# Post-norm tails worked by token halves over four weight slots

### What does this kernel compute?

```python
def rms_norm(x, g):
    y = x * lax.rsqrt(jnp.mean(x * x, axis=-1, keepdims=True) + NORM_EPS)
    return y * g
...
x = x + rms_norm(mixed, mix_post_g)              # mixed = [o_da, o_hg] @ w_out
h = rms_norm(x, cross_pre_g)
...
x = x + rms_norm(o @ w_co, cross_post_g)         # w_co: 512 x 2048
h = rms_norm(x, ffn_pre_g)
gate, up = jnp.split(h @ w_ffn_in, 2, axis=-1)
x = x + rms_norm((silu(gate) * up) @ w_ffn_out, ffn_post_g)
# second block: the same with w_out_2 and the second feed-forward layer
```

### Which lines change?

The tail worked by halves is four slots long in place of three; for `co3` it takes the groups `co2` and `co3` together, so both groups are multiplied for block 0 and then for block 1. The sum of the first three squares is made and scaled to a mean before the last square is known (`post_part`), and one operation finishes the mean (`post_mean`). ScalarE scales both the last and the third quarter of a block; VectorE scales and adds two quarters and only adds the third. In the feed-forward tails the last quarter's product with the gain goes to a buffer of its own (`LAST`) and no longer waits for the square. The cast of the slot after the tail moves from before half 0 to between the halves. In the diff, blank lines are left out; `through_halves` is changed for ScalarE and VectorE alike and shown once, and GpSimd's and the semaphores' declarations are left out where they only follow.

```diff
             return groups[name][-1]
+        def tail_of(name):
+            return [i for n in (("co2", "co3") if name == "co3" else (name,)) for i in groups[n]][-4:]
+        def head_of(name):
+            return [i for i in groups[name] if i not in tail_of(name)]
...
             free_of[f"{n}3", 0] = [(s_tmul, 8 * i + 7), (s_tmul, 8 * i + 8)]
+            if n == "co":
+                free_of["co2", 0] = [(s_tmul, 8 * i + 5), (s_tmul, 8 * i + 7)]
+                free_of["co3", 0] = [(s_tmul, 8 * i + 6), (s_tmul, 8 * i + 8)]
...
         SG, SU = [[U(k)[:, 0:1024], U(k)[:, 1024:2048]] for k in range(2)]
+        LAST = [SG[0][:, 512 * k:512 * k + 512] for k in range(2)]
...
             def by_token_halves(name, H, L):
-                banks, ids = unit[name, 0], groups[name]
-                head, tail = ids[:-3], ids[-3:]
                 k = 0
-                wait_unit(name)
-                for i in head:
+                if head_of(name):
+                    wait_unit(name)
+                for i in head_of(name):
                     wait_low(i)
                     hi, lo = parts(i)
                     for j in range(2):
                         for b in range(2):
-                            o, bs = PS[:, banks[b], :], slice(b * P, b * P + P)
+                            o, bs = PS[:, unit[name, 0][b], :], slice(b * P, b * P + P)
...
                 for b in range(2):
-                    o, bs = PS[:, banks[b], :], slice(b * P, b * P + P)
-                    for n, i in enumerate(tail):
+                    c, bs = k, slice(b * P, b * P + P)
+                    for n, i in enumerate(tail_of(name)):
+                        group = [x for x in groups if i in groups[x]][0]
+                        o = PS[:, unit[group, 0][b], :]
+                        if i == first(group):
+                            c = 0
+                            if b == 0:
+                                wait_unit(group)
                         wait_low(i)
                         hi, lo = parts(i)
                         for j in range(2):
-                            c = k + 2 * n + j
-                            end = j == 1 and i == tail[-1]
+                            end = j == 1 and i == last(group)
                             mm(o, L[:, c, bs], hi[:, j, :], c == 0, False)
                             mm(o, H[:, c, bs], lo[:, j, :], False, False)
                             t = mm(o, H[:, c, bs], hi[:, j, :], False, end)
+                            c += 1
                         if b:
                             t.then_inc(s_slot, 1)
-                    if b == 0:
-                        t.then_inc(s_half, 1)
+                        elif i == last(group):
+                            t.then_inc(s_half, 1)
...
             by_token("co1", BH, BL)
-            by_token("co2", BH, BL)
...
                         sides.behind(i)
-            def through_halves(name, count, half):
-                tail = groups[name][-3:]
-                for i in groups[name][:-3]:
+            def through_halves(name, half):
+                for i in head_of(name):
                     upto(i + LA)
                     sides.behind(i - 0.5)
                     sides.behind(i)
-                upto(tail[0] + LA)
-                g.wait_ge(s_half, count)
+                upto(tail_of(name)[-1])
                 half(0)
-                g.wait_ge(s_slot, tail[-1] + 1)
+                upto(tail_of(name)[-1] + 1)
...
                           pool_task(), gla_out_task(), row_task(4))
-            def post_norm(n, b, M, r):
+            def post_norm(n, b, third, last_quarter):
                 g.wait_ge(s_prs, 2 * n + b + 1)
-                m = M[:, b, 1536:2048]
-                act(m, m, scale=r).then_inc(s_psc, 1)
+                r = stat(f"post_scale{n}{b}", 1)
+                act(last_quarter, last_quarter, scale=r).then_inc(s_psc, 1)
+                act(third, third, scale=r).then_inc(s_pth, 1)
...
                 def half(b):
-                    square(b, 3, unit[f"{name}3", 0], 8 * i + 6 + b)
-                    g.wait_ge(s_tmul, 8 * i + 7 + b)
-                    post_norm(n, b, M23, stat(f"post_scale{n}{b}", 1))
-                through_halves(f"{name}3", halves, half)
+                    if name == "co":
+                        done = 8 * i + 4 + 2 * b
+                        if b:
+                            g.wait_ge(s_slot, last("co2") + 1)
+                        else:
+                            g.wait_ge(s_half, halves - 1)
+                        square(b, 2, unit["co2", 0], done)
+                    else:
+                        done = 8 * i + 5 + b
+                    if b:
+                        g.wait_ge(s_slot, last(f"{name}3") + 1)
+                    else:
+                        g.wait_ge(s_half, halves)
+                    square(b, 3, unit[f"{name}3", 0], done + 1)
+                    g.wait_ge(s_tmul, done + 2)
+                    post_norm(n, b, M23[:, b, 1024:1536], M23[:, b, 1536:2048])
+                through_halves(f"{name}3", half)
...
                             g.wait_ge(s_flast, 2 * f + k + 1)
-                            post_norm(n, k, M23, stat(f"post_scale{n}{k}", 1))
+                            g.wait_ge(s_fgain, 3 * f + 3)
+                            post_norm(n, k, M23[:, k, 1024:1536], LAST[k])
                         if p == 2 and c == 3:
-                            through_halves(f"{tag}o2_3", (3, 5)[f], half)
+                            through_halves(f"{tag}o2_3", half)
...
                           pool_task(), gla_out_task(), row_task(4))
+            def post_part(n, b, ssq):
+                part = stat(f"post_part{n}{b}", 1)
+                red(part, ssq[:, b, 0:3], ALU.add).then_inc(s_part, 1)
+                g.wait_ge(s_part, 4 * n + 2 * b + 1)
+                mean(part, part, D).then_inc(s_part, 1)
             def post_mean(n, b, ssq):
-                total = stat(f"post_sum{n}{b}", 1)
-                red(total, ssq[:, b, :], ALU.add).then_inc(s_pv, 1)
-                g.wait_ge(s_pv, 4 * n + 2 * b + 1)
-                mean(stat(f"post_mean{n}{b}", 1), total, D).then_inc(s_pv, 1)
+                g.wait_ge(s_part, 4 * n + 2 * b + 2)
+                stt(stat(f"post_mean{n}{b}", 1), ssq[:, b, 3:4], 1.0 / D, stat(f"post_part{n}{b}", 1),
+                    ALU.mult, ALU.add).then_inc(s_pv, 1)
             def post_add(n, b):
                 g.wait_ge(s_prs, 2 * n + b + 1)
-                for c in range(3):
+                for c in range(2):
                     x = X[:, b, 512 * c:512 * c + 512]
                     stt(x, M23[:, b, 512 * c:512 * c + 512], stat(f"post_scale{n}{b}", 1), x,
                         ALU.mult, ALU.add).then_inc(s_xv, 1)
+                x = X[:, b, 1024:1536]
+                g.wait_ge(s_pth, 2 * n + b + 1)
+                tt(x, M23[:, b, 1024:1536], x, ALU.add).then_inc(s_xv, 1)
...
                 def half(b):
-                    g.wait_ge(s_tsq, 8 * i + 7 + b)
-                    if b == 0:
-                        gain(0, 3, unit[f"{name}3", 0])
-                        g.wait_ge(s_tmul, 8 * i + 7)
+                    if name == "co":
+                        done = 8 * i + 4 + 2 * b
+                        g.wait_ge(s_tsq, done + 1)
+                        gain(b, 2, unit["co2", 0])
+                        post_part(n, b, ssq)
+                    else:
+                        done = 8 * i + 5 + b
+                        if b == 0:
+                            g.wait_ge(s_tsq, done + 1)
+                            post_part(n, 0, ssq)
+                            post_part(n, 1, ssq)
+                    g.wait_ge(s_tsq, done + 2)
                     post_mean(n, b, ssq)
-                    if b:
-                        gain(1, 3, unit[f"{name}3", 0])
+                    gain(b, 3, unit[f"{name}3", 0])
                     post_add(n, b)
-                through_halves(f"{name}3", halves, half)
+                through_halves(f"{name}3", half)
...
                         def half(k):
+                            if k:
+                                g.wait_ge(s_slot, last(f"{tag}o2_3") + 1)
+                            else:
+                                g.wait_ge(s_fsq, 8 * f + 6)
+                                post_part(n, 0, ssq)
+                                post_part(n, 1, ssq)
+                                g.wait_ge(s_half, (4, 6)[f])
                             add(k, unit[f"{tag}o2_3", 0])
+                            g.wait_ge(s_gb, (48, 80)[f])
+                            g.wait_ge(s_fadd, 8 * f + 7 + k)
+                            tt(LAST[k], M23[:, k, cs], GB[:, 0, cs], ALU.mult).then_inc(s_flast, 1)
                             g.wait_ge(s_fsq, 8 * f + 7 + k)
                             post_mean(n, k, ssq)
-                            g.wait_ge(s_gb, (48, 80)[f])
```

(26 more changed lines are left out.)

### What did one profiled run look like?

How to read it: one execution, slowest core, us unless ns; L and a number is a source line. 1 busy time by engine, 2 the same in 40 slices (tenths; PEclk the granted TensorE clock), 3 DMA queues, 4 the chain that set the end, 5 groups by cost and what they waited for, 6 DMA issues and landing times.

```text
span 2850.4 us, 37224 instructions
## 1 busy us (share of the span) xinstructions
PE 2814.0 (99%) x15204; PEld 2430.1 (85%) x15204; DVE 1762.5 (62%) x1974; ACT 1401.4 (49%) x1708; POOL 96.9 (3%) x71
## 2 busy tenths in 40 slices
PE   8999999999999999999999999999999999999998
PEld 7888888888888888887898888888888888888886
DVE  5778865665645655566677755666566655655555
ACT  6655454664444443445445545454454444444443
POOL 0000000110000000002001000000010000000001
PEclk9999999999999999999999999999999999999999
DMA  8555455556666666655555565665556666566655
GB/s 301 158 168 163 137 180 180 170 170 199 185 200 184 185 197 195 190 181 174 166 150 158 166 193 155 193 198 191 191 179 186 198 194 191 183 190 200 187 185 162
DMA packets 432090, 522.66 MB, mean 183 GB/s; under 512 B 18032, under 2 KB 346144, under 8 KB 431280
## 3 DMA queue, kind: packets, MB, share of 16 engines
q1 hardware_dynamic: 430304, 512.62, 57.9%
q0 software_dynamic: 1328, 7.42, 0.7%
q10 hardware_dynamic: 288, 0.24, 0.0%
HBM read 518.11 MB, written 2.11 MB: 183 GB/s over the span
## 4 chain that ended last, share of the span: by engine, by line
PE 93%; DVE 3%; DMA 2%; ACT 1%; issue 1%; POOL 0%; DVEq 0%; SPq 0%; ACTq 0%
PE PS L468 92%; DVE RL L1388 1%; DVE X L1394 1%; DMA RAW<-in_w_ffn_out 1%; PE PS L471 1%; DMA RAW<-in_w_in 1%; DVE AR L1388 0%; ACT RH L933 0%; ACT SP L933 0%; POOL ST L2007 0%; DVE A_HL L1394 0%; DMA AR<-in_x_turned 0%; DMA RAW<-in_w_cq 0%; ACT AR L933 0%; POOL RL L1984 0%
## 5 line engine op out<-in xcount | busy, mean ns | idle before, releaser
L1388 DVE TENSOR_TENSOR RL<-RAW,RH 128x1024 fp32r<-128x1024 f32 x955 | 1164.2, 1232 | 878.1 <-ACT RH L933 874.5
L933 ACT ACTIVATE RH<-RAW 128x1024 fp32r<-128x1024 f32 (+1 forms) x961 | 1004.7, 1057 | 958.8 <-PE PS L468 544.1
L468 PE MATMUL PS<-A_HL,RH 128*128 128x512 f32 (+1 forms) x3280 | 794.9, 393 | 8.7 <-ACT RH L933 7.8
L468 PEld LDWEIGHTS PS<-A_HL,RH 128*128 128x128 f32 (+1 forms) x3280 | 602.2, 189 | 128.7 <-issue 9.0
L468 PE MATMUL PS<-RH,A_HL 128*128 128x512 f32 x1728 | 537.7, 390 | 0.0
L468 PE MATMUL PS<-B_HL,RH 128*128 128x512 f32 x1856 | 444.3, 391 | 0.5 <-DVE B_HL L1394 0.5
L468 PE MATMUL PS<-A_HL,RL 128*128 128x256 f32 (+1 forms) x3280 | 437.9, 284 | 0.0
L468 PEld LDWEIGHTS PS<-A_HL,RL 128*128 128x128 f32 (+1 forms) x3280 | 422.3, 191 | 17.9 <-DVE RL L1388 0.6
L468 PEld LDWEIGHTS PS<-B_HL,RH 128*128 128x128 f32 x1856 | 340.9, 188 | 66.6 <-DVE B_HL L1394 0.7
L468 PEld LDWEIGHTS PS<-RH,A_HL 128*128 128x128 f32 x1728 | 324.4, 188 | 67.2 <-issue 0.2
L468 PE MATMUL PS<-RL,A_HL 128*128 128x512 f32 x864 | 336.1, 389 | 0.0
(11 more groups left out here) (108 smaller groups left out, 977.0 us busy)
## 6 DMA issues: line engine op xcount, KB each, us to landing
RAW<-in_w_in SPq DMA_DIRECT2D x288, 512.0 KB, 3.9
RAW<-in_w_ffn_in SPq DMA_DIRECT2D x176, 512.0 KB, 4.5
RAW<-in_w_ffn_out SPq DMA_DIRECT2D x88, 512.0 KB, 4.7
RAW<-in_w_ffn_gate SPq DMA_DIRECT2D x88, 512.0 KB, 4.3
RAW<-in_w_ffn_up SPq DMA_DIRECT2D x88, 512.0 KB, 4.6
RAW<-in_w_ffn_down SPq DMA_DIRECT2D x88, 512.0 KB, 4.7
RAW<-in_w_out SPq DMA_DIRECT2D x64, 512.0 KB, 4.6
RAW<-in_w_branch_b SPq DMA_DIRECT2D x32, 512.0 KB, 4.2
```

The source lines that it names most:

```text
L468: return g.matmul(o, l, r, start=start, stop=stop, skip_group_check=True)
L933: return g.activation(o, i, f, bias=bias, scale=scale, accum_out=accum)
L1388: return g.tensor_tensor(o, a, b, f)
```

### How long did it take before?

| | |
|---|---|
| median of three runs | 2852.41 us (2852.08 to 2854.41) |
| the profiled execution, its time and its span | 2852.19 us, 2850.4 us |
| granted TensorE clock, mean | 0.996 |
| TensorE (PE) busy | 2814.0 us, 99% |
| VectorE (DVE) busy | 1762.5 us, 62% |
| ScalarE (ACT) busy | 1401.4 us, 49% |
| GpSimd (POOL) busy | 96.9 us, 3% |
| chain that ended last | PE 93%, DVE 3%, DMA 2%, ACT 1%, issue 1% |

### What happened to the run time?

The edit hardly moved the run time (-0.19%).

The changed kernel takes 2848.23 us (median of 22 runs, 2844.14 to 2854.57) against 2854.38 us for the kernel before in the same rounds (22 runs, 2850.86 to 2857.60). The ratio is 0.9981 with a 95% interval of 0.9974 to 0.9987: 3.7 to 7.4 us, or 0.13% to 0.26%, faster. Repeated in other rounds it gave 2847.17 against 2852.84 us, ratio 0.9981 (0.9972 to 0.9990). The profiled execution took 2847.43 us with a span of 2845.6 us, against 2852.19 and 2850.4 us before. The kernel before, 2852.41 us when the forecast was made, came out about 2 us higher in these rounds, so differences inside one set of rounds are what counts.

A forecast was written before the change was run, and what follows sets the result against it. TensorE, 99% busy, was taken to bound the kernel, with the gain in the chain after each product's last matmul: 0.95 + 0.95 + 3.0 + 2.7 + 1.6 = 9.2 us saved, so 2843.2 us, range 2840.5 to 2847.5 us.

The forecast's parts named there:

- wo3 and W3, 0.95 us each: At these two tails a fourth slot starts block 0 1.36 us earlier, so block 1's adds begin sooner, saving 0.95 us each.
- the other three tails: Block 1 starts sooner: 3.0 us in the first feed-forward tail, 2.7 us in the last, 1.6 us for co.
- the scaled adds bring nothing: In the tails at wo3 and W3 the adds still take about 3.05 us, since GpSimd's add stretches one of them.
- outside the five tails nothing here changes its work: Across the kernel: TensorE, 99% busy, keeps the same work except in the tails at wo3, co, W3 and both feed-forward products.
- The prediction's rival for a slower kernel: co2 and co3 as one tail: TensorE waits for casts behind co1's eviction, about 3 us, giving 2853 us; slower 0.02.

### Why was the prediction right and where it was wrong?

The forecast was 2843.2 us, 9.2 us saved, in a range of 2840.5 to 2847.5 us. Measured were 2848.23 us and a ratio of 0.9981 to the kernel before in the same rounds, about 5.4 us saved.

**The main cause of the gain** is that the norm's chain behind the last matmul of each product got shorter, above all because block 0 starts earlier. With the whole change the five stretches from the last matmul of a product to the next product or the end shrink from 47.95 to 39.13 us. With every tail put back to its old length and the rest of the change kept, they are 45.18 us. So 6.05 of the 8.82 us go with the fourth slot and the joint tail of co2 and co3, and 2.77 us with the rest. **The main cause of the shortfall** is new waits for casts and row scales ahead of and behind the tails, some 3.3 us. They come with the longer tails, so in the time these bring less than their 6.05 us: in the same rounds the kernel with the old tail lengths took 2849.64 us, the whole change 2847.17 us and the kernel before 2852.84 us.

**Right: wo3 and W3, 0.95 us each.** The argument was that VectorE, still adding block 0 to x, made block 1's mean late, and that six matmuls more would free it in time. Measured were 0.91 and 0.95 us; with three slots in every tail both stretches went back to 7.6 us. The mechanism is right for this kernel but not the only way to it: with three slots the adds for block 0 ended in time at wo3 (496.60, the square of block 1 known at 496.71), and the mean was late by the cast of 1.21 us that the change moves between the halves. The shorter mean brought block 0's adds forward by 0.98 us (W3), the cast of 1.21 us took all of that back, and the fourth slot makes up for it. Whether three slots do as well with the cast left where it was, no run shows.

**Right in mechanism, near in size: the other three tails.** Ahead of the third norm 3.0 us were forecast and 2.55 came, at the end 2.7 and 2.56, at co 1.6 and 1.85. Ahead of the third norm block 1 was read 1.3 us after the last matmul ended, near the 1.2 us reckoned. Most of the shortfall lies after that: from that read to the end of the adds the reckoning took 5.4 us (6.1 us in the kernel before, less 0.7), and 5.7 us were measured (1320.56 to 1326.27). The five stretches were forecast to give 9.2 us together and gave 8.82.

**Right: the scaled adds bring nothing.** The adds were put at about 3.05 us with ScalarE's help and 3.09 without. They took about 3.1 us; with the third quarter scaled and added by VectorE again, 3.09. In every kernel one of them runs against GpSimd's own add of 1.7 us.

**Wrong: "outside the five tails nothing here changes its work", and the sum built on it.** This is the step that failed. The sum had no term for waits of TensorE for casts and row scales outside the stretches it priced. They cost some 3.3 us in the repeated profile of the changed kernel, and in the first one more:

- In the feed-forward tails one slot is cast only after the group before has been evicted from PSUM. GpSimd's gain of 2.4 us runs beside that cast, and three casts take 4.83 us where each alone takes 1.23. With the fourth slot in the tail, TensorE takes only block 0 from the first of the four and so asks for the next one 1.36 us sooner. The wait ahead of the third norm was 0.34 us before. In the four profiles with four slots and unaltered casts (two of them of the changed kernel) it was 1.88, 1.20, 1.60 and 0.38 us; in the other two with three slots 0.87 us and none. In the last product it was none with three slots and 0.5, 1.3, 0.4 us and none with four. These are single profiles, and the two sets overlap. What sorts them is how late the weights of an earlier slot landed: with four slots ScalarE was idle for them 1.59 to 2.61 us, and the waits grew with that from 0.38 to 1.88 us. At 2.39 us with four slots TensorE waited 1.60 us, at 2.45 us with three 0.34 us. So the fourth slot adds about 1.3 us to the wait, and the landing of the weights sets the rest. With the casts moved ahead of the eviction the wait was 1.19 us and stood on a weight still in flight. The gain of the fourth slot in these two tails (2.66 us) and its cost nearly cancel: with three slots there the ratio was 0.9976, within the noise of 0.9981.
- After co, the joint tail moves one cast, whose remainder GpSimd makes, from inside the tail into the norm. The row scales come 0.3 to 1.3 us late in all five profiles with the joint tail, and not at all late in the three without it. That the wait goes with the joint tail and its order of casts is shown; that this one cast makes it is not.
- Once, after the wait of 1.88 us, TensorE ran at half clock for 3.4 us, which cost 1.7 us (4.2 less 2.5 for eleven matmuls). After the waits of 1.60 us and less it did not, so this cost belongs to that profile and not to the change as such.

The prediction's rival for a slower kernel did name this mechanism, casts pinned behind an eviction while slots are used up in half the time, with about 3 us of waits. It put it at co, where TensorE waited for a cast in none of the profiles, and coupled it to casts between the halves that delay block 1 in every inner tail. With four slots they did not at wo3 and W3, and ahead of the third norm the delay was already in the forecast. It stood as a rival and not as a term of the sum, although the kernel before already waited 0.34 us for that very cast: no slack was left for a slot wanted earlier. With the 3.3 us that were measured in the repeat, 8.8 us become 5.5 us; the single profiles scatter by more than the 0.1 us between this and the 5.4 us of the medians.

That the time fell outside the range, 0.7 us above its end, took one thing more, the level: the kernel before stood at 2854.38 us in these rounds, 2.0 us above the 2852.41 us that the forecast was built on. On the old level a saving of 5.4 us would have given 2847.0 us, just inside, and on the new level the 8.8 us of the stretches would have given 2845.6 us, well inside.

### What carries over to other kernels?

When work at the end of a stage is reordered so that its buffers are consumed faster, look ahead of the stage as well as behind it: find the wait for those buffers in the old trace, and if it is not zero, earlier demand turns into new wait nearly one for one (here 1.36 us sooner, about 1.3 us more). Price both sides from the same rows, the tail that gets shorter and the supply that is asked for earlier; here 8.8 us became 5.4. When several parts of a change act on one chain, look for one that undoes another: at W3 the moved cast took back what the shorter mean had gained. Giving a part of a busy engine's operation to another engine paid nothing here, because a third engine's operation beside it set how long the rest took.

### What did the runs show of the hardware?

What GpSimd's add does to VectorE's was nearly the same for both forms of the add. Beside GpSimd's add of 1.68 to 1.76 us, the plain add took 1.66 to 1.73 us, and the scaled one, which takes 0.75 us alone, up to 1.79 us. The Trainium skill, "SBUF — State Buffer", section "SBUF: two separate sides", says that the two engines share a pair of ports as an exclusive lock, which a GpSimd operation or a VectorE operation with two SBUF inputs (the latter only against a GpSimd operation that reads SBUF) holds for its whole length while the other waits. This trace agrees: VectorE's third add at W3 began 0.57 us after GpSimd's and ended 0.55 us after it (4.24 against 3.69 us past 2100), not far from one add's own 0.7 us, so it seems to have stood still in between.

TensorE's granted clock fell from 1.00 to 0.50 once after it had stood still for 1.88 us between matmuls (it did not after 1.60, 1.20 and 1.19 us), and the matmuls of 512 columns then had their starts 0.427 us apart from 1309.21 to 1311.77. The Trainium skill, "TensorE: Matmul & The Clock Gate", section "Wait — 56ns, not 53.3ns?", gives 426.7 ns for such a matmul at 1.2 GHz; the trace agrees. In the norms the clock also fell in some profiles and not in others: around the fourth norm it was 0.50 for 3.4 us with feed-forward tails of three slots, and 1.00 throughout in the changed kernel, although both had the same stretch of 6.69 us.
